# Order of key and value tiles, x transfers and query weight requests in the input projection of a decoder layer on eight cores

## The chip, the cores and the metric

The kernel runs on all eight cores of one Trainium2 chip. The cores run the same program on their own share of the tokens (2048 each, with 2048 positions before them as context) and exchange nothing. The time is the device time of the slowest core, in microseconds (us). A core has five engines with a queue of instructions each: TensorE (PE, matrix products), VectorE (DVE), ScalarE (ACT), GpSimd (POOL) and SyncE (SP, which here only issues transfers). They meet only through semaphores. Transfers run on 16 DMA engines per core, which serve one queue for each engine that issues.

## The reference

A layer of a decoder on x (2 x 8192 x 1024): a parallel mixer, cross attention into 256 memory tokens, and a SwiGLU FFN, each behind an RMS norm and added to x. The mixer is what matters here:

```python
def parallel_mixer(xn, cos, sin, w_in, q_norm_g, k_norm_g, pool_w, pool_scale, w_out):
    proj = xn @ w_in                                 # (B,S,3072)
    q, k, v, u = jnp.split(proj, [Q_W, Q_W + KV_W, Q_W + 2 * KV_W], axis=-1)
    q = rope_partial(rms_norm(q, q_norm_g), cos, sin) * (HEAD_DIM ** -0.5)
    k = rope_partial(rms_norm(k, k_norm_g), cos, sin)
    ...   # three dilated window attentions over k and v, merged
    pooled = pool_mixer(u, pool_w, pool_scale)
    return jnp.concatenate([attn, pooled], axis=-1) @ w_out
```

`w_in` has 512 columns for k, 512 for v, 512 for u and 1536 for q.

## The kernel before

A core's tokens are 32 tiles of 128: tiles 0 to 15 are the context, of which only k and v are needed, tiles 16 to 31 its own, of which q (three units) and u are needed too. A **unit** is one tile times 512 columns: eight matmuls (one for each 128 rows of the contraction) into one PSUM bank. `UNITS` is the order of the units: k of tiles 0 to 3, v of tiles 0 to 3, then k, v of tile 4, k, v of tile 5, and so on; banks go round five at a time for the context. Each engine walks the same list; the place in it is called a **slot**, and what an engine does in a slot is written out by hand:

- TensorE: when a tile is new, `gram(T)` (L440: x times itself, whose diagonal gives the row's sum of squares; it waits for `row_sum(T-1)`, as both use one bank), then `unit(s)` (L431; it waits until the bank's last unit was read), then `turn(p)` (L455, four transposes) of the key unit five slots back, if that was one.
- VectorE: `normed` of the key unit two slots back (L1161: PSUM times the inverse root into qs, which has three buffers, so it waits for `turn(p-3)`), `reduce` of the key unit one slot back (L1151), `turned` of the unit six slots back (L1178: transposed keys into KT), then `row_sum(T)` if the tile is new (L1135, L1140), then its part of `scale_w` (L1117).
- ScalarE: of the unit one slot back `square` (L847) for a key or `evict` (L876) for a value; `inverse` (L854, L856) for a key; then `row_rms(T)` if the tile is new (L830, L833), then `scale_w` (L806) and `load_w` (L819).
- GpSimd: `rope` of the key unit two slots back (L1430 to L1437), `load_x` (L1396, x from f32 to bf16 on the way), its part of `scale_w` (L1411), and the convolution's matrices.
- SyncE: the first four halves of weights (L1558), then `store_v(T)` (L1562) as each value tile is evicted: 128 KB to HBM in pieces of 256 bytes, since the attention reads v in another order later.

Weights come in halves of 1 MB (`w_in_t`, `load_w(n)`): n = 0, 1 for k, 2, 3 for v, 4 to 9 for q, 10, 11 for u. They land in one of four buffers `wst`, and `scale_w(n, ks)` turns them with the norm's gain to bf16, shared between ScalarE, VectorE and GpSimd. Halves 2 and 3 are scaled in slot (3, k), half 4 + i in slot (8 + i, v). A half is asked for once its buffer was scaled away: 4 to 7 in slots (4, k) and (5, k), 8 to 11 in slots (9, k) to (12, k), all by ScalarE. x comes in the transfers of `X_LOADS`: tiles 0, 1, 2 and 3, then fours, from tile 20 twos; the first five (up to tile 11) are asked for at the start, 12 to 15 at tile 5, 16 to 19 at tile 9.

An evicted value tile lies in one of eight buffers `vst`; the eviction of tile T waits from T = 8 on until the store of tile T - 8 has landed:

```python
                    if T >= 8:
                        act.wait_ge(l_vst[v_buffer(T)], v_stores(v_buffer(T), T))
```

After the projections come the attention (its values read from HBM), the output projection, cross attention and the FFN; the change touches none of these.

Of the kernel before, what the change touches and what calls it, by code (L numbers as in the profile page):

```python
# [22 lines left out]
C_CQS, C_EPS = 34, 35  # L23
# [10 lines left out]

UNITS = [(_T, "k") for _T in range(4)] + [(_T, "v") for _T in range(4)]
for _T in range(4, 32):
    if _T < 16:
        UNITS += [(_T, "k"), (_T, "v")]  # L40
    else:
        UNITS += [(_T, "v"), (_T, "q0"), (_T, "q1"), (_T, "q2"), (_T, "k")]
        if _T == 16:
            UNITS += [(15, "u"), (16, "u")]
        elif _T < 28:
            UNITS += [(_T, "u")]
        elif _T == 31:
            UNITS += [(t, "u") for t in range(28, 32)]
# [21 lines left out]

PAIR_OF = {(T, ws[-1]): (T, ws) for T, ws in PAIRS}
SLOTS = NU + 5
X_LOADS = [(0, 1), (1, 1), (2, 2)] + [(4 * b, 4) for b in range(1, 5)] + [(T, 2) for T in range(20, 32, 2)]
X_OF = {T0 + t: i for i, (T0, n) in enumerate(X_LOADS) for t in range(n)}
W_ORDER = [0, 1, 3, 4, 5, 2]
W_COL = {"k": 0, "v": 1, "u": 2, "q0": 3, "q1": 4, "q2": 5}
# [86 lines left out]
def build_program():  # L163
# [25 lines left out]
    with es:  # L189
# [102 lines left out]
        def col(i):  # L292
            return cols[:, i:i + 1]
# [6 lines left out]
        def st(base, i, n=1):  # L300
            return stat[:, base + i:base + i + n]
# [488 lines left out]
        def act_program(act):  # L790
# [29 lines left out]

            def row_rms(T):
                i = T % 4
                if T >= 4:
                    act.wait_ge(s_vst, T - 3)
                act.wait_ge(s_init, 3)
                if T < 17:
                    act.wait_ge(s_s0, T + 1)
                else:
                    act.wait_ge(s_ms, T - 16)
                act.activation(out=st(RR, i), in_=st(S0, i), func=AF.Ln, bias=col(C_EPS),  # L830
                               scale=1.0 if T < 17 else 1.0 / D).then_inc(s_rrl, 1)
                act.wait_ge(s_rrl, T + 1)
                act.activation(out=st(RR, i), in_=st(RR, i), func=AF.Exp, scale=-0.5).then_inc(s_rr, 1)  # L833

            def row_square(T):
                i = T % 4
# [32 lines left out]
            def evict(u):  # L869
                T, what = u  # L870
                act.wait_ge(s_unit, UNIT[u])
                act.wait_ge(s_rr, T + 1)
                if what == "v":
                    if T >= 8:
                        act.wait_ge(l_vst[v_buffer(T)], v_stores(v_buffer(T), T))
                    act.activation(out=vst[v_buffer(T)], in_=psb[unit_bank(UNIT[u] - 1)], func=AF.Copy,  # L876
                                   scale=st(RR, T % 4)).then_inc(s_vst, 1)
                else:
                    if T >= 18:
                        act.wait_ge(s_conv, min(T - 17, 16))  # L880
                    if T < 18:
                        act.wait_ge(l_vst[4 + T % 3], 32)
                    act.activation(out=ust[T % 3], in_=psb[unit_bank(UNIT[u] - 1)], func=AF.Copy,
                                   scale=st(RR, T % 4)).then_inc(s_ust, 1)

            def pool_in(T):
                act.wait_ge(s_conv, T - 15)
# [40 lines left out]
            for s in range(NU):  # L928
                T = max(t for t, _ in UNITS[:s + 1])
                slot_rest(s)  # L930
                if T > seen:
                    seen = T
                    row_rms(T)
                if UNITS[s][1] == "q0" and 17 <= T < 31 or UNITS[s] == (16, "u"):
                    row_square(T + 1)
                if UNITS[s] == (3, "k"):
                    scale_w(2, (1, 3))
                    scale_w(3, (1, 3))
                if UNITS[s][1] == "k" and T in (4, 5):
                    load_w(2 * T - 4)  # L940
                    load_w(2 * T - 3)
                if UNITS[s][1] == "k" and T in (9, 10, 11, 12):
                    load_w(T - 1)
                if s + 1 < NU and UNITS[s][1] == "v" and T < 16:
                    if T in W_SCALED:
                        scale_w(W_SCALED[T], (0, 2))
# [131 lines left out]
        def dve_program(dve):  # L1078
# [119 lines left out]
            for s in range(NU):  # L1198
                T = max(t for t, _ in UNITS[:s + 1])
                slot_rest(s)  # L1200
                if T > seen:
                    seen = T
                    row_sum(T)
                if UNITS[s] == (3, "k"):
                    scale_w(2, (0, 2))
                    scale_w(3, (0, 2))
                if UNITS[s][1] == "v" and T < 16:
# [177 lines left out]
        def pool_program(pool):  # L1385
# [15 lines left out]
            load_x(2)  # L1401
            load_x(3)
            load_x(4)

            def scale_w(n, ks):
                c, hf = W_ORDER[n // 2], n % 2
# [37 lines left out]
            for s in range(NU):  # L1444
                T = max(t for t, _ in UNITS[:s + 1])
                if T > seen:
                    seen = T
                    if T % 4 == 1 and 3 <= T // 4 + 2 < 6:
                        load_x(X_OF[4 * (T // 4 + 2)])
                    if T % 2 and 19 <= T <= 27:  # L1450
                        load_x(X_OF[T + 3])
                    if T == 18:
                        wload(mk16, mask_d[:, 0:256], l_mk16)
                        wload(mk4, mask_d[:, 256:1280], l_mk4)
                        wload(mk1_0, mask_d[:, 1280:2304], l_mk10)
                slot_rest(s)
                if UNITS[s][1] == "v" and T < 16:
                    if T in W_SCALED:
                        scale_w(W_SCALED[T], (3,))
# [95 lines left out]
        def sp_program(sp):  # L1555
# [17 lines left out]
            sp.dma_start(out=cols, in_=cols_d).then_inc(l_cols, 16)  # L1573
            load_w(0)
            load_w(1)
            sp.wait_ge(l_x[1], 16)
            load_w(2)
            load_w(3)
            for T in range(32):
# [220 lines left out]
```

## Time and profile before

| | |
|---|---|
| median of 3 runs | 1002.06 us (1001.91 to 1003.05) |
| the profiled execution | 1003.82 us |
| its span on the slowest core (core 3) | 1002.3 us |
| spans of the other cores | 991.5 to 1000.0 us |
| TensorE busy | 950.5 us, 95% of the span |
| VectorE, ScalarE, GpSimd busy | 402.6, 388.7, 244.0 us |
| mean granted TensorE clock of the cores | 0.993 to 0.995 |

The profile is of one execution. A page lists each engine's busy time, the chain of work that ended last and the costliest groups of instructions. A timeline row gives the start, the duration, the engine, the line of the kernel, the operation, what it writes from what it reads, how many instructions were merged, and in brackets how long the engine had stood before and what ended that. A row of the windows gives a stretch and in it each engine's busy time and count of instructions, then the granted TensorE clock, the share of the DMA engines and the rate. In a transfer row the last number is the median time from issue to landing in us. Times are from the start of the core's span. "arena" is the on-chip memory, "psall" PSUM, "v_scr" the stored values in HBM, "xt" x, "w_in_t" the weights of the input projection.

### The profile page before, as it was taken

The numbers are of one execution on the slowest core, as the hardware profiler recorded it, in microseconds if no ns is written. First come the engines' busy times: TensorE is split into PE (matmuls) and PEld (weight loads), VectorE is DVE, ScalarE is ACT, GpSimd is POOL, SyncE is SP. The second block draws the span as 40 slices with busy tenths as digits, with TensorE's granted clock in tenths as the row PEclk, the third lists the DMA queues.
The fourth block names the chain that finished last, engine by engine and source line by source line (L and its number), as shares of the span: only waits on it lengthen the run. The fifth ranks groups of instructions, "written<-read, shape, count | busy, mean of one in ns | idle before, by whom it ended". The sixth has DMA issues, their size and how long they took to land.

```text
span 1002.3 us, 16968 instructions; the slowest of 8 cores (991.5 to 1002.3 us)
## 1 busy us (share of the span) xinstructions
PE 950.5 (95%) x5632; PEld 474.0 (47%) x5632; DVE 402.6 (40%) x665; ACT 388.7 (39%) x727; POOL 244.0 (24%) x332
## 2 busy tenths in 40 slices
PE   4798999999988888999999999999999999999998
PEld 2354555555557764444444444444444444444443
DVE  5355555555636554666765212112421211221111
ACT  4357767776678761365762111112000111111000
POOL 2267454445620024324540300000000000010000
PEclk9799999999999999999999999999999999999999
DMA  9799354343188899000520553440585345547461
GB/s 198 146 257 259 82 103 87 79 75 74 41 203 147 203 271 231 13 1 6 95 44 0 92 87 63 70 84 11 110 136 112 56 71 84 84 74 126 94 135 55
DMA packets 68068, 104.29 MB, mean 104 GB/s; under 512 B 28304, under 2 KB 39312, under 8 KB 65808
## 3 DMA queue, kind: packets, MB, share of 16 engines
q0 software_dynamic: 28672, 50.99, 33.8%
q1 hardware_dynamic: 38016, 43.70, 15.1%
q10 hardware_dynamic: 1296, 8.52, 2.6%
q8 instruction: 48, 0.79, 0.3%
q14 instruction: 36, 0.29, 0.1%
HBM read 141.60 MB, written 12.58 MB: 154 GB/s over the span
## 4 chain that ended last, share of the span: by engine, by line
PE 85%; DMA 4%; issue 4%; DVE 3%; ACT 3%; ACTq 0%; DVEq 0%; POOL 0%; SPq 0%; POOLq 0%
PE psall L431 18%; PE psall L773 15%; PE psall L750 15%; PE psall L740 15%; PE psall L581 5%; PE psall L645 3%; PE psall L592 2%; PE psall L547 2%; PE psall L529 2%; PE psall L551 2%; DMA arena<-masks 2%; DMA arena<-w_in_t 2%; PE psall L455 2%; PE psall L609 1%; DMA arena<-xt 1%
## 5 line engine op out<-in xcount | busy, mean ns | idle before, releaser
L431 PE MATMUL psall<-arena 128*128 128x512 bf16 x1032 | 238.8, 385 | 8.1 <-DVE arena L1117 7.2
L750 PE MATMUL psall<-arena 128*128 128x512 bf16 x704 | 166.3, 379 | 1.8 <-DVE arena L1308 1.8
L740 PE MATMUL psall<-arena 128*128 128x512 bf16 x704 | 166.3, 379 | 0.0
L1370 DVE TENSOR_TENSOR arena<-arena,psall 128x512 bf16<-128x512 f32 x88 | 60.5, 688 | 242.8 <-PE psall L750 239.8
L773 PE MATMUL psall<-arena 128*128 128x512 bf16 x704 | 152.4, 379 | 3.6 <-DVE arena L1370 2.2
L431 PEld LDWEIGHTS psall<-arena 128*128 128x128 bf16 x1032 | 98.6, 98 | 118.7 <-issue 14.2
L1073 ACT ACTIVATE arena<-psall 128x512 f32<-128x512 f32 x88 | 52.5, 597 | 254.1 <-PE psall L740 254.0
L773 PEld LDWEIGHTS psall<-arena 128*128 128x128 bf16 x704 | 68.6, 98 | 87.4 <-issue 5.0
L750 PEld LDWEIGHTS psall<-arena 128*128 128x128 bf16 x704 | 68.8, 98 | 85.1 <-issue 2.3
L740 PEld LDWEIGHTS psall<-arena 128*128 128x128 bf16 x704 | 68.9, 98 | 83.0
L1489 POOL TENSOR_TENSOR arena<-arena 128x512 bf16<-128x512 f32 (+1 forms) x72 | 71.8, 1015 | 127.9 <-PE psall L609 57.8
L1151 DVE TENSOR_REDUCE arena<-arena 128x4 f32<-128x512 bf16 x80 | 54.6, 684 | 70.8 <-ACT arena L847 70.4
L1387 POOL DMA_DIRECT2D arena<-w_gu_t x22 | 16.5, 752 | 256.1 <-PE psall L750 248.4
L1359 DVE TENSOR_TENSOR arena<-psall,arena 128x512 f32<-128x512 f32 x32 | 22.1, 692 | 123.3 <-PE psall L773 123.3
L1161 DVE TENSOR_TENSOR arena<-psall,arena 128x512 bf16<-128x512 f32 x80 | 52.3, 687 | 37.6 <-ACT arena L856 23.7
L1260 DVE TENSOR_TENSOR arena<-psall,arena 128x512 f32<-128x512 f32 x64 | 44.0, 689 | 51.1 <-PE psall L581 37.1
L581 PE MATMUL psall<-arena 128*128 128x512 bf16 x256 | 59.2, 379 | 0.6 <-DVE arena L1260 0.6
L1430 POOL TENSOR_TENSOR arena<-arena 128x256 f32<-128x256 bf16 (+1 forms) x48 | 28.2, 588 | 123.9 <-DVE arena L1161 123.9
L847 ACT ACTIVATE arena<-psall 128x512 bf16<-128x512 f32 x80 | 47.6, 596 | 25.7 <-PE psall L431 22.7
L1266 DVE SCALAR_TENSOR_TENSOR arena<-arena 128x512 bf16<-128x512 f32 (+1 forms) x72 | 56.4, 835 | 0.0
L969 ACT ACTIVATE arena<-psall 128x1024 bf16<-128x1024 f32 x48 | 48.0, 1020 | 13.1 <-PE psall L529 13.0
L1233 DVE TENSOR_TENSOR arena<-arena 128x1024 bf16<-128x1024 bf16 x48 | 33.1, 692 | 35.2 <-ACT arena L969 31.7
(119 smaller groups left out, 948.8 us busy)
## 6 DMA issues: line engine op xcount, KB each, us to landing
arena<-w_gu_t POOLq DMA_DIRECT2D x22, 1024.0 KB, 8.7
arena<-w_d_t POOLq DMA_DIRECT2D x8, 1408.0 KB, 14.9
arena<-w_in_t ACTq DMA_DIRECT2D x8, 1024.0 KB, 13.0
arena<-xr SPq DMA_DIRECT2D x4, 2048.0 KB, 19.4
outT<-arena SPq DMA_DIRECT2D x32, 256.0 KB, 3.8
arena<-xn SPq DMA_DIRECT2D x15, 512.0 KB, 5.4
arena<-w_in_t SPq DMA_DIRECT2D x4, 1024.0 KB, 11.8
arena<-xt POOLq DMA_DIRECT2D x4, 1024.0 KB, 27.3
```

Source lines behind the costliest of these rows:

```text
L431: ins = pe.matmul(psb[bank], lhsT=xs(T, kc), rhs=wch[c][:, kc * 512:(kc + 1) * 512], start=kc == 0, stop=kc == 7)
L581: ins = pe.matmul(bank, lhsT=wout[:, kc * 1024 + oc * 128: kc * 1024 + oc * 128 + 128], rhs=src, start=kc == 0, stop=kc == 7)
L740: ins = pe.matmul(psb[2 + (2 * n) % 4], lhsT=w[:, kc * 512 + fl * 128: kc * 512 + fl * 128 + 128], rhs=hnh[:, kc * 1024 + t2 * 512: kc * 1 ...
L750: ins = pe.matmul(psb[3 + (2 * n) % 4], lhsT=w[:, kc * 512 + 256 + fl * 128: kc * 512 + 256 + fl * 128 + 128], rhs=hnh[:, kc * 1024 + t2 * ...
L773: ins = pe.matmul(psb[on % 2], lhsT=wdn[m % 2][:, f * 256 + ol * 128: f * 256 + ol * 128 + 128], rhs=actv[f][:, t2 * 512:(t2 + 1) * 512], ...
L969: act.activation(out=Pt[u % 4], in_=psall[:, b0 * 512:(b0 + 2) * 512], func=AF.Exp, scale=float(128.0 ** 0.5)).then_inc(s_exp, 1)
L1073: act.activation(out=sgb[n % 2], in_=psb[2 + (2 * n) % 4], func=AF.Silu).then_inc(s_sg, 1)
L1151: dve.tensor_reduce(out=st(SQ, (p % 4) * 8 + j * 4, 4), in_=sqb1[(n - 1) % 2].rearrange("p (h d) -> p h d", h=4), axis=mybir.AxisListType. ...
L1161: dve.tensor_tensor(out=ap2(qs[p % 3], 0, 128, j * 512, [[128, 4], [1, 128]]), in0=ap2(psb[bank], 0, 128, 0, [[128, 4], [1, 128]]), in1=ap ...
L1266: dve.scalar_tensor_tensor(out=dst_, in0=src, scalar=col(gcol + kc), in1=rsd[i % 2][:, 0:n], op0=ALU.mult, op1=ALU.mult).then_inc(s_nrm, 1)
L1370: dve.tensor_tensor(out=actv[f][:, t2 * 512:(t2 + 1) * 512], in0=sgb[n % 2], in1=psb[3 + (2 * n) % 4], op=ALU.mult).then_inc(s_act, 1)
L1489: pool.tensor_tensor(out=rsq[kc][:, 0:n], in0=src, in1=src, op=ALU.mult).then_inc(s_nsq, 1)
```

## The change

The keys of tiles 0 to 7 now stand in front of the values of tiles 0 to 7. x of tiles 4 to 7 comes in two transfers of two tiles. Only tiles 0 to 7 of x are asked for at the start (still five transfers); 8 to 11 are asked for in slot (6, k), 12 to 15 in slot (4, v). SyncE asks for the halves 2 and 3 when x of tiles 2 and 3 has landed, before when that of tile 1 had. They are scaled in slot (7, k). Halves 4 and 5 are asked for in slot (1, v), 6 and 7 in slot (3, v). The inverse roots of the rows (RR) get eight columns in place of four, as eight tiles now wait for their eviction, and `row_rms` waits for the eviction eight tiles back.

```diff
-UNITS = [(_T, "k") for _T in range(4)] + [(_T, "v") for _T in range(4)]
-for _T in range(4, 32):
+UNITS = [(_T, "k") for _T in range(8)] + [(_T, "v") for _T in range(8)]
+for _T in range(8, 32):
...
-X_LOADS = [(0, 1), (1, 1), (2, 2)] + [(4 * b, 4) for b in range(1, 5)] + [(T, 2) for T in range(20, 32, 2)]
+X_LOADS = [(0, 1), (1, 1), (2, 2), (4, 2), (6, 2)] + [(4 * b, 4) for b in range(2, 5)] + [(T, 2) for T in range(20, 32, 2)]
...
             def row_rms(T):
-                if T >= 4:
-                    act.wait_ge(s_vst, T - 3)
+                if T >= 8:
+                    act.wait_ge(s_vst, T - 7)
...
-                act.activation(out=st(RR, i), in_=st(S0, i), func=AF.Ln, bias=col(C_EPS),
+                rr = st(RR, T % 8)
+                act.activation(out=rr, in_=st(S0, i), func=AF.Ln, bias=col(C_EPS),
...
-                act.activation(out=st(RR, i), in_=st(RR, i), func=AF.Exp, scale=-0.5).then_inc(s_rr, 1)
+                act.activation(out=rr, in_=rr, func=AF.Exp, scale=-0.5).then_inc(s_rr, 1)
...
-                if UNITS[s] == (3, "k"):
+                if UNITS[s] == (7, "k"):
                     scale_w(2, (1, 3))
                     scale_w(3, (1, 3))
-                if UNITS[s][1] == "k" and T in (4, 5):
-                    load_w(2 * T - 4)
-                    load_w(2 * T - 3)
+                if UNITS[s] in ((1, "v"), (3, "v")):
+                    load_w(UNITS[s][0] + 3)
+                    load_w(UNITS[s][0] + 4)
...
-                if UNITS[s] == (3, "k"):
+                if UNITS[s] == (7, "k"):
                     scale_w(2, (0, 2))
                     scale_w(3, (0, 2))
...
-                    if T % 4 == 1 and 3 <= T // 4 + 2 < 6:
-                        load_x(X_OF[4 * (T // 4 + 2)])
+                    if T in (9, 13):
+                        load_x(X_OF[T + 7])
...
                 slot_rest(s)
+                if UNITS[s] == (6, "k"):
+                    load_x(X_OF[8])
+                if UNITS[s] == (4, "v"):
+                    load_x(X_OF[12])
...
-            sp.wait_ge(l_x[1], 16)
+            sp.wait_ge(l_x[2], 16)
             load_w(2)
             load_w(3)
```

## Rows read from the trace of the kernel before

**Rows 1.** The page, the chain that ended last, by engine.
```profile
PE 85%; DMA 4%; issue 4%; DVE 3%; ACT 3%; ACTq 0%; DVEq 0%; POOL 0%; SPq 0%; POOLq 0%
```
**Rows 2.** Timeline of TensorE, core 3, 25 to 39 us.
```profile
28.43 1.86 PE L431 MATMUL psall<-arena 128*128 128x512 bf16 x4 [3.68 <-DVE arena L1117]
33.03 5.28 PE L431 MATMUL psall<-arena 128*128 128x512 bf16 x12 [2.74 <-DVE arena L1117]
```
**Rows 3.** Windows of 1 us, core 3: PE, PEld, DVE, ACT, POOL, clock, DMA, GB/s.
```profile
28.00:29.00 1.00, 0.57 (x2) 0.35 (x3) 0.68 (x2) 1.00 (x2) 0.00 (x0) 0.63 1.01 285
...
38.00:39.00 1.00, 1.00 (x8) 0.65 (x7) 0.20 (x1) 0.54 (x1) 0.00 (x0) 0.75 0.13 23
```
**Rows 4.** Timeline of all engines, core 3, 20 to 25 us.
```profile
20.70 0.58 ACT L847 ACTIVATE arena<-psall 128x512 bf16<-128x512 f32 x1
...
23.27 0.60 ACT L847 ACTIVATE arena<-psall 128x512 bf16<-128x512 f32 x1
...
24.57 0.28 DVE L1135 SCALAR_TENSOR_TENSOR arena<-psall,arena 128x128 bf16<-128x128 f32 x1
```
**Rows 5.** The same timeline, 38 to 40 us.
```profile
38.11 0.58 PE L455 MATMUL psall<-arena 128*128 128x128 bf16 x4
...
38.80 0.69 DVE L1161 TENSOR_TENSOR arena<-psall,arena 128x512 bf16<-128x512 f32 x1 [3.80 <-PE psall L455]
39.40 0.48 DVE L1178 TENSOR_SCALAR arena<-psall,arena 128x512 bf16<-128x512 bf16 x1
```
**Rows 6.** The same timeline, 75 to 77 us.
```profile
75.70 0.48 DVE L1178 TENSOR_SCALAR arena<-psall,arena 128x512 bf16<-128x512 bf16 x1
...
76.09 0.28 DVE L1135 SCALAR_TENSOR_TENSOR arena<-psall,arena 128x128 bf16<-128x128 f32 x1
...
76.53 0.61 PE L440 MATMUL psall<-arena 128*128 128x128 bf16 x8 [0.71 <-DVE arena L1135]
```
**Rows 7.** Timeline of TensorE, core 3, 54 to 59 us.
```profile
54.57 0.61 PE L440 MATMUL psall<-arena 128*128 128x128 bf16 x8
55.02 3.62 PE L431 MATMUL psall<-arena 128*128 128x512 bf16 x16
58.47 0.39 PE L455 MATMUL psall<-arena 128*128 128x128 bf16 x4
58.70 0.61 PE L440 MATMUL psall<-arena 128*128 128x128 bf16 x8
```
**Rows 8.** Timeline of ScalarE, core 3, at 28 us: half 2.
```profile
27.78 1.33 ACT L806 ACTIVATE arena<-arena 128x512 bf16<-128x512 f32 x2 [1.54 <-DMA arena<-w_in_t]
```
**Rows 9.** Timeline of ScalarE, core 3, 62 to 77 us.
```profile
62.47 0.60 ACT L847 ACTIVATE arena<-psall 128x512 bf16<-128x512 f32 x1
...
71.11 0.67 ACT L876 ACTIVATE arena<-psall,arena 128x512 bf16<-128x512 f32 x1
...
76.10 0.67 ACT L876 ACTIVATE arena<-psall,arena 128x512 bf16<-128x512 f32 x1
```
**Rows 10.** Transfers, core 3: stores issued at 41 and at 52 us.
```profile
v_scr<-arena SPq DMA_DIRECT2D x1, 128.0 KB, 2.1
...
v_scr<-arena SPq DMA_DIRECT2D x1, 128.0 KB, 29.0
```
**Rows 11.** Transfers, core 1: the store issued at 52 us.
```profile
v_scr<-arena SPq DMA_DIRECT2D x1, 128.0 KB, 14.3
```
**Rows 12.** Queues, core 3, 40 to 44 us: packets, MB, share (q1: SyncE's).
```profile
q1 hardware_dynamic: 1056, 0.26, 28.2%
```
**Rows 13.** Queues, core 3, 60 to 64 us (q10: ScalarE's, the weights).
```profile
q10 hardware_dynamic: 191, 1.35, 96.1%
q1 hardware_dynamic: 189, 0.05, 5.4%
```
**Rows 14.** Queues, core 1, 52 to 57 us, x moving on q0 beside them.
```profile
q10 hardware_dynamic: 136, 0.98, 58.0%
...
q1 hardware_dynamic: 131, 0.03, 5.1%
```

More of the change, by code:

```diff
@@ L876, in evict @@
                     act.activation(out=vst[v_buffer(T)], in_=psb[unit_bank(UNIT[u] - 1)], func=AF.Copy,
-                                   scale=st(RR, T % 4)).then_inc(s_vst, 1)
+                                   scale=st(RR, T % 8)).then_inc(s_vst, 1)
                 else:
@@ L883, in evict @@
                     act.activation(out=ust[T % 3], in_=psb[unit_bank(UNIT[u] - 1)], func=AF.Copy,
-                                   scale=st(RR, T % 4)).then_inc(s_ust, 1)
+                                   scale=st(RR, T % 8)).then_inc(s_ust, 1)
             def pool_in(T):
@@ L1403, in pool_program @@
             load_x(4)
+            assert X_LOADS[5] == (8, 4)
             def scale_w(n, ks):
```

## The prediction

> **What bounds the kernel now.** I read the page first: TensorE is busy nearly throughout and carries 85% of the chain that ended last [rows 1]. So a microsecond that TensorE stands in the projection stage is one of the whole, and the change touches only the stage's first 100 us. The timeline of TensorE shows two holes there: after the keys of tile 3 it stands 3.68 us until the first half of the value weights is scaled, runs four matmuls, and stands 2.74 us for the second half [rows 2]. The windows show the granted clock: 0.63 in the microsecond after the first hole, back to full inside the one from 38 [rows 3]. The twelve matmuls after the second hole take 5.28 us, 0.44 each, where sixteen later take 3.45 (rows at 55.02 and 58.47), 0.216 each [rows 2, 7]. So holes and clock cost 6.4 + some 3.6 = 10.0 us: what the change can win at most. Tile 8 begins at 58.70 [rows 7].
>
> From there on the projections are bound elsewhere: TensorE waits at `gram` for VectorE's row sum, 0.71 us at tile 12 [rows 6]. The step is 4.99 us a tile, eviction to eviction [rows 9], against TensorE's 4.13 (54.57 to 58.70) [rows 7]: ScalarE squares, scales query weights, evicts v, and the row sum comes behind it. I call this the ScalarE chain; its square of k8 starts at 62.47 [rows 9].
>
> **The change, part by part.**
>
> *Weights and x.* The value weights are asked for when x 2 and 3 have landed instead of x 1, but x 8 to 11 no longer stand in front. They were scaled from 27.78 on [rows 8] and at 32.4 (just before the 33.03 of [rows 2]); even 3 us later they are in time, since eight key tiles cannot end before 35. x 4 to 7 land before their grams by the same easing. I cost this at nothing; cover: 5 us and more.
>
> *The eight key tiles: a lockstep.* `normed(p)` on VectorE waits for `turn(p-3)` (L1158: qs has three buffers). For keys in a row, `turn(p-3)` stands in TensorE's slot p+2, behind `unit(p+2)`, and `normed(p)` in VectorE's slot p+2, ahead of `reduce(p+1)` and `row_sum(p+2)`, for which `gram(p+3)` waits. Before shows the wait once, with no gram behind it: `normed(3)` stood 3.80 us and started when the turn at 38.11 had ended [rows 5]. After, it closes a ring in slots 5, 6 and 7. Steps: gram 0.45, unit 1.73, turn 0.23 [rows 7]; turn's end to normed 0.11 (38.69 to 38.80; start to start it is turn + 0.11), each long VectorE step 0.60 [rows 5]; turned to row sum 0.39, row sum to the next gram 0.44 [rows 6].
> - Slots 4 and 5 start as ScalarE and VectorE allow: square to square is 2.57 us [rows 4]. From the row sum of tile 3 at 24.57 [rows 4]: gram(4) 25.0; row_sum(4) 27.5, gram(5) 27.9, k5, turn(0) to 30.3.
> - Slot 5's VectorE part: 0.11 + 0.60 + 0.60 + 0.44 = 1.75: gram(6) at 32.1. Slot 6: 2.41 + 0.11 + 3 x 0.60 (turned comes in; its last step 0.39) + 0.44, that is 4.5: gram(7) 36.6. Slot 7: turn(2) ends 39.0, row_sum(7) at 40.7.
> - Then the value weights, which lay ready for 10 us, are scaled only now: `scale_w` stands in slot (7, k) on ScalarE behind `row_rms(7)`: 41.55, four activations of 0.665 (1.33 for two [rows 8]) to 44.2. v0's last matmul starts at 44.3, v0 ends at 44.6.
> - Seven more value units 12.1 and turns 3 to 7 1.1: tile 8 at 57.9.
>
> So TensorE is 0.8 us earlier than 58.70, plus 0.45 for two turns that before stand behind 58.70: 1.2 of the possible 10.0. The ScalarE chain gains more: nothing hangs on k7 any more, square(k8) starts right behind k8, at 60.3 instead of 62.47: 2.2 earlier. As the chain decides up to tile 16 (TensorE's waits there give it room to follow), the stage would end **2.2 us** earlier. Clock: TensorE stands 2.9 us before v0, less than the 3.68 of [rows 2]; bounds 0 and 2.7 us (half of the 5.4 from 33.03 to its return [rows 2, 3]); I take 0.
>
> *The v stores.* This is the price I expect. `evict(T)` of v on ScalarE waits from T = 8 on for the store of v(T-8) (L875). Before, v0 to v3 were stored from 36.4 to 43, with the DMA engines nearly free: 2.1 us from issue to landing [rows 10]. v5, issued at 52, took 29.0, on core 1 14.3 [rows 10, 11]; it was needed 35 us later. After, all eight are stored between 47.6 and 59, every 1.95 us, and the four halves of query weights are asked for at 47.7, 48.2, 50.1 and 50.6, x 12 to 15 at 50.8, and x 16 to 19 at 58, when v7 is done, as POOL has nothing else to do. Needed: v0 at 63.9, v1 at 68.9, v2 at 73.9 (evictions at 71.11 and 76.10 [rows 9], less 2.2; v0 5.0 ahead).
>
> How fast is a store? A queue alone moved 1056 of its packets, two stores, in 4 us [rows 12]. Next to the weights both queues moved the same number, 189 and 191 in 4 us: 47 per us [rows 13]. With x as third, 131 and 136 in 5 us: 27 per us [rows 14]. So the engines take a packet of each in turn, though a store's packet holds 0.25 KB and a weight's 7 (0.26 MB in 1056, 1.35 in 191). A store is 528 packets: 2, 11 or 20 us.
> - v0: ahead of the weights, lands at 50 to 51. In time.
> - v1: issued 49.5, moves from 51.5; 2 us at 47, then (x) 434 packets at 27, 16 us: 69.6. Late by 0.7.
> - v2 follows it. By 53.5 w 4 to 7 (4 x 128 rows of 8 KB) have moved 165 packets, the other 347 take 13 us at 27: 66.4. w 8, asked for at 65, runs on to 71.1; w 9, asked for at 71, moves from about 76 (an estimate: beside x) to 80.7. x 12 to 19 (1024 packets from 53.5) runs all the time. So v2 moves 40 packets by 71.1; in the pause of the weights, beside x alone, I take 60 per us (between 47 and 264, and near 47), 294 by 76; 127 by 80.7; the last 67 by 81.8. Late by 7.9 in all, v1's 0.7 within it.
> - While ScalarE waits it asks for no further weights; the backlog drains and v3 to v7 pass at up to 264 per us. No further wait.
> Bounds: v2 moved at 27 per us all the way lands at 89, a wait of 15; if the weights start 5 us after they are asked for, v1 and v2 slip ahead, v3 needs 20 us from 53, and the first one late is v4 (89 against 83.9): 5 us. And nothing, if stores pass unhindered. I take 7.9, the value between, since the equal packet counts are the plainest rows in this part.
> By the Trainium skill ("DMA: Bandwidth & Descriptors", section "Queues, rings and completion order") an engine drains a whole packet, typically 9 to 17 descriptors, of one ring before it switches; the 33 descriptors that a store has on each engine would then pass in a few turns. By that rule v1 and v2 would be in time and the kernel 2.2 us faster, not 5.7 slower. The trace shows packets of 0.25 KB in equal number with the others and stores that take 14 to 29 us, so the measurement speaks against it.
>
> *Rest.* The waits taken out of `row_rms` and the eight RR columns never bind: the value was evicted long before. Loads x 16 and 20 keep their places. A stall of 8 us lets the clock fall again; TensorE is then a tile ahead of the chain and can give back 3 us, so I add nothing.
>
> **The sum.** -2.2 + 7.9 = +5.7 us in the profiled execution of before, which took 1003.82 us around a span of 1002.3. The median of its runs is 1002.06, 1.8 below it; on that the sum gives 1007.8, or 1008.
>
> **Rivals.**
> - *Stores pass in time* (whatever the mechanism, one-packet turns not deciding): -2.2, 1000. For it: before, no eviction ever waited for a store, and v5 on core 1 took half the time of core 3. Against: what made room there, a pause between the requests for weights, is what the change fills.
> - *No lockstep, full gain*: 10.0 less the 2.7 us of scaling by ScalarE in front of v0, so -7.5: 994.5. Against it stands the 3.80 us row; only a wait that I misread would free it.
> - *Gain eaten by the clock*: stores in time, but TensorE falls to 1.2 GHz before v0 and takes 2.7 us back: +0.5, 1002.5. For it: busy only half of slots 5 to 7.
> - *Other side, larger*: v1 and v2 both at 27 per us, or stores lagging as on core 3 (29.0 against 14.3 [rows 10, 11]): 15 - 2.2, 1015. From what point: if v2 lands after 76, the change loses.
> That the values wait for their weights as before is excluded by 10 us.
>
> **How the numbers follow.** A measurement of this kernel tells 0.2% (2 us) from nothing. Store wait: 0.60, own range 1004 to 1015, all slower. Stores in time: 0.18, half of it faster by over 0.2%, half within. Clock: 0.14, within. Full gain: 0.08, faster. So faster 0.17, same 0.23, slower 0.60. The range 999.5 to 1015 leaves out the full gain and the worst store waits.
>
> **What would show it.** In the changed profile: `normed` (L1161) waiting for the turn three times between 30 and 40, grams 4.5 us apart; v0 starting near 42 with matmuls 0.67 apart; tile 8's gram at 58 +- 1; stores of v1 and v2 with 15 to 30 us to landing; ScalarE standing before an eviction (L876) of v9 or v10 for several us, the releaser a DMA to v_scr, and TensorE standing behind it near 80. I am wrong if no eviction waits (then 1000), or if grams 5, 6 and 7 follow at 2.5 us (then 994.5).

## The result

The changed kernel takes 1018.49 us (median of 4 runs, 1015.24 to 1020.52) against 1001.98 us (1001.77 to 1003.05) for the kernel before in the same comparison: ratio 1.0156, 95% interval 1.0135 to 1.0176. It is slower by 16.5 us; forecast were 1008 and a range up to 1015. The profiled execution took 1015.24 us; its slowest core is core 1, span 1013.7 us. Before, the slowest was core 3, so where a figure depends on the core I compare core 1 with core 1, or means over all eight.

All of it is there by tile 16: 16.0 us in the mean of the cores (95.25, now 111.25), and still 16.0 at the end of the projections. Means over the eight cores, in us, of the start of tile 8's and of tile 16's `gram`, of the end of the last projection unit, and of the span (e1 to e11 are the kernels of the next section):

| kernel | gram(8) | gram(16) | last unit | span | median | ratio to before [95%] |
|---|---|---|---|---|---|---|
| before | 58.2 | 95.25 | 284.6 | 995.4 | 1001.98 | |
| changed | 61.3 | 111.25 | 300.6 | 1009.9 | 1018.49 | 1.0156 [1.0135, 1.0176] |
| e1_vst16 | 60.6 | 96.25 | 291.2 | 999.8 | 1005.40 | 1.0066 [1.0040, 1.0092] |
| e2_qs6 | 53.97 | 102.0 | 291.4 | 999.65 | 1007.76 | 1.0080 [1.0043, 1.0116] |
| e3_both | 53.9 | 89.8 | 284.5 | 994.05 | 999.88 | 0.9991 [0.9965, 1.0018] |
| e4_store1k | 60.6 | 97.8 | 289.2 | 998.1 | 1004.81 | 1.0053 [1.0030, 1.0076] |
| e5_order | 60.4 | 106.95 | 296.3 | 1005.1 | 1011.52 | 1.0081 [1.0061, 1.0102] |
| e6_both_pw | 53.8 | 89.96 | 279.3 | 988.2 | 993.56 | 0.9905 [0.9887, 0.9924] |
| e7_earlyw | 61.3 | 101.1 | 290.5 | 998.8 | 1008.45 | 1.0059 [1.0025, 1.0093] |
| e8_before_qs6 | 57.5 | 94.5 | 283.85 | 993.3 | 999.35 | 0.9967 [0.9951, 0.9984] |
| e9_all | 55.1 | 90.3 | 279.7 | 990.15 | 997.85 | 0.9938 [0.9918, 0.9958] |
| e10_before_pw | 59.0 | 96.0 | 285.4 | 995.4 | 1001.43 | |
| e11_vst16_pw | 60.9 | 97.1 | 286.7 | 996.1 | 1002.67 | 1.0005 [0.9986, 1.0024] |

The kernel before had medians of 1000.52, 1003.12 and 1003.44 us beside e1 to e4, e5 to e8, and e9 to e11; each ratio is to the executions beside it. Medians and ratios leave out executions in which a whole die ran at a lower clock (four of the six of e2, two of the ten of e9, two of the four of e10, one each of e4, e5 and e11), so those of e2, e5 and e10 rest on two executions.

**The chain of waits.** The page of the changed kernel, first by engine (the line that answers to [rows 1], DMA there 4%), and the trace's chain between 30 and 115 us on core 1 (start, length, what):

```profile
PE 84%; DMA 8%; DVE 3%; issue 2%; ACT 1%; SPq 0%; ACTq 0%; DVEq 0%; POOLq 0%
...
52.75 0.70 ACT arena L877
53.51 38.83 DMA v_scr<-arena
92.58 0.43 issue
```

One transfer carries 38.83 us of the chain: the store of v2, issued behind its eviction at 52.75 and landed only when the eviction of v10 starts, at 92.43.

**The eight keys.** Timeline of TensorE, changed kernel, core 1 (columns as in the rows of before: start, duration, engine, line, operation, count, time stood before and what ended it):

```profile
28.85 1.89 PE L431 MATMUL psall<-arena 128*128 128x512 bf16 x8
...
32.71 0.61 PE L440 MATMUL psall<-arena 128*128 128x128 bf16 x8 [1.74 <-DVE arena L1136]
...
37.40 0.61 PE L440 MATMUL psall<-arena 128*128 128x128 bf16 x8 [2.13 <-DVE arena L1136]
37.84 3.45 PE L431 MATMUL psall<-arena 128*128 128x512 bf16 x8
41.09 0.55 PE L455 MATMUL psall<-arena 128*128 128x128 bf16 x4
44.48 0.38 PE L431 MATMUL psall<-arena 128*128 128x512 bf16 x1 [2.84 <-DVE arena L1118]
45.12 3.15 PE L431 MATMUL psall<-arena 128*128 128x512 bf16 x7 [0.27 <-ACT arena L806]
...
79.47 1.01 PE L440 MATMUL psall<-arena 128*128 128x128 bf16 x8 [5.64 <-DVE arena L1136]
...
97.86 1.01 PE L440 MATMUL psall<-arena 128*128 128x128 bf16 x8 [8.22 <-DVE arena L1136]
...
112.67 0.61 PE L440 MATMUL psall<-arena 128*128 128x128 bf16 x8
```

Grams 5, 6 and 7 start at 28.41, 32.71 and 37.40. The eight matmuls of k7 take 3.45 us where those of k5 take 1.89, and those of v0 3.15 and more. The two holes of [rows 2] (3.68 and 2.74, core 3) have become four smaller ones (1.74, 2.13, 2.84, 0.27), and two large ones came in at 79 and 97. VectorE on the same core shows the ring: ahead of v0 three `normed` (now L1162) wait for a turn, in place of the single one of [rows 5]. Two more follow (2.73 and 0.64 us, at 48.65 and 50.96) with no gram close behind them.

```profile
31.07 0.69 DVE L1162 TENSOR_TENSOR arena<-psall,arena 128x512 bf16<-128x512 f32 x1 [2.55 <-PE psall L455]
...
35.37 0.69 DVE L1162 TENSOR_TENSOR arena<-psall,arena 128x512 bf16<-128x512 f32 x1 [2.55 <-PE psall L455]
...
41.75 0.69 DVE L1162 TENSOR_TENSOR arena<-psall,arena 128x512 bf16<-128x512 f32 x1 [4.23 <-PE psall L455]
...
48.65 0.69 DVE L1162 TENSOR_TENSOR arena<-psall,arena 128x512 bf16<-128x512 f32 x1 [2.73 <-PE psall L455]
```

The windows of 2 us (stretch, PE, PEld, DVE, ACT, POOL, granted clock, DMA share, GB/s) show the granted clock at 1.00, then at the lower of its two levels (1.2 of 2.4 GHz) in k7 and again in v0:

```profile
36.00:38.00 2.00, 0.60 (x9) 0.57 (x10) 1.41 (x6) 1.01 (x5) 1.51 (x4) 1.00 0.00 0
38.00:40.00 2.00, 2.00 (x7) 0.76 (x5) 0.00 (x0) 0.47 (x1) 1.03 (x2) 0.50 0.31 16
...
46.00:48.00 2.00, 2.00 (x6) 0.68 (x5) 0.00 (x0) 1.29 (x3) 0.00 (x0) 0.50 0.04 6
```

**The stores.** Timeline of ScalarE, changed kernel, core 1 (ACTq: a transfer asked for by ScalarE), answering to [rows 9]:

```profile
44.25 2.56 ACT L806 ACTIVATE arena<-arena 128x512 bf16<-128x512 f32 x4
...
50.61 0.69 ACT L877 ACTIVATE arena<-psall,arena 128x512 bf16<-128x512 f32 x1
50.74 0.82 ACTq L819 DMA_DIRECT2D arena<-w_in_t  x2
...
64.23 0.60 ACT L848 ACTIVATE arena<-psall 128x512 bf16<-128x512 f32 x1 [0.79 <-PE psall L431]
...
74.05 0.69 ACT L877 ACTIVATE arena<-psall,arena 128x512 bf16<-128x512 f32 x1 [6.36 <-DMA v_scr<-arena]
...
79.93 0.69 ACT L877 ACTIVATE arena<-psall,arena 128x512 bf16<-128x512 f32 x1 [0.77 <-DMA v_scr<-arena]
...
92.43 0.69 ACT L877 ACTIVATE arena<-psall,arena 128x512 bf16<-128x512 f32 x1 [7.39 <-DMA v_scr<-arena]
...
97.44 0.67 ACT L877 ACTIVATE arena<-psall,arena 128x512 bf16<-128x512 f32 x1
```

The evictions of tiles 8, 9 and 10 stand 6.36 + 0.77 + 7.39 = 14.52 us for a store; none did before. On the eight cores they stand 3.9 to 7.4, 0.3 to 1.6 and 6.5 to 8.5 us, in all 12.15 to 15.27, mean 13.8. On core 1 the chain is already late before the first of them: its square of k8 starts at 64.23, against 61.71 on core 1 before. 2.5 and 14.5 make 17.0 of the 17.7 us by which core 1's gram(16) is later (94.98, now 112.67). From 92.43 on the step is 5.0 us again, that of [rows 9].

Queues, changed kernel, core 1 (packets, MB, share of the 16 engines; q10 ScalarE's, q1 SyncE's, q0 GpSimd's), windows of 2 us from 52, 66, 74 and 90 us, answering to [rows 13, 14]:

```profile
q10 hardware_dynamic: 54, 0.44, 74.6%
...
q10 hardware_dynamic: 56, 0.40, 52.1%
q0 software_dynamic: 51, 0.10, 42.0%
q1 hardware_dynamic: 54, 0.01, 5.2%
...
q0 software_dynamic: 169, 0.28, 94.4%
q1 hardware_dynamic: 168, 0.04, 15.6%
...
q1 hardware_dynamic: 1533, 0.38, 86.2%
```

With three queues at work each moves about 27 packets per us, as in [rows 14]. Beside x alone, from 72 to 78 us, the stores move 77 to 120 per us, again as many as x (154 beside 151, 168 beside 169, 239 beside 239 in 2 us each). v0's store was asked for at 51.37, yet at 52 to 54 only the weights move; the first of its packets are recorded after 56. Once ScalarE stands for v10, asks for no more weights, and x has nearly ended, the backlog runs at 767 packets per us.

### The profile page after: what moved, and what is told of

It is laid out like the page before. It is cut to its first block, busy times and chain, and to the rows that moved or that the text cites. A ratio compares the mean times of both kernels' runs of the same rounds, so it can differ in the third digit from the quotient of the medians.

```text
span 1013.7 us, 16965 instructions; the slowest of 8 cores (1005.1 to 1013.7 us)
## 1 busy us (share of the span) xinstructions
PE 952.5 (94%) x5632; PEld 474.0 (47%) x5632; DVE 402.4 (40%) x665; ACT 388.5 (38%) x727; POOL 244.3 (24%) x333
## 4 chain that ended last, share of the span: by engine, by line
PE 84%; DMA 8%; DVE 3%; issue 2%; ACT 1%; SPq 0%; ACTq 0%; DVEq 0%; POOLq 0%
PE psall L431 19%; PE psall L750 15%; PE psall L740 15%; PE psall L773 13%; PE psall L581 5%; DMA v_scr<-arena 4%; PE psall L645 3%; PE psall L592 2%; PE psall L547 2%; PE psall L529 2%; PE psall L551 2%; DMA arena<-w_d_t 2%; PE psall L455 2%; PE psall L609 1%; DMA arena<-masks 1%
## 5 line engine op out<-in xcount | busy, mean ns | idle before, releaser
L1371 DVE TENSOR_TENSOR arena<-arena,psall 128x512 bf16<-128x512 f32 x88 | 60.4, 687 | 242.9 <-PE psall L750 239.8
L1388 POOL DMA_DIRECT2D arena<-w_gu_t x22 | 16.5, 753 | 255.8 <-PE psall L750 248.1
L1162 DVE TENSOR_TENSOR arena<-psall,arena 128x512 bf16<-128x512 f32 x80 | 52.2, 686 | 45.4 <-ACT arena L857 23.5
## 6 DMA issues: line engine op xcount, KB each, us to landing
arena<-w_in_t SPq DMA_DIRECT2D x4, 1024.0 KB, 11.9
```

Source lines behind the costliest of these rows:

```text
L1162: dve.tensor_tensor(out=ap2(qs[p % 3], 0, 128, j * 512, [[128, 4], [1, 128]]), in0=ap2(psb[bank], 0, 128, 0, [[128, 4], [1, 128]]), in1=ap ...
L1371: dve.tensor_tensor(out=actv[f][:, t2 * 512:(t2 + 1) * 512], in0=sgb[n % 2], in1=psb[3 + (2 * n) % 4], op=ALU.mult).then_inc(s_act, 1)
```

## The experiments

My theory: two independent losses. (A) From tile 8 on evictions wait for stores whose small packets take turns with those of weights and x. (B) The keys in a row close a ring over the three `qs` buffers, which delays grams 6, 7 and v0 and lets the clock fall. Rivals: the stores are slow for their bytes or because the weights were asked for just ahead of them; the ring costs nothing, the clock alone does.

**e1_vst16: no eviction of the first sixteen tiles waits for a store.** Eight more buffers lie in memory that is free until the queries of tile 16 are turned; that step now waits for their stores, and no such wait shows on any core. Line numbers in this and the other experiments are shifted by a few.

```diff
-    return T % 8 if T < 16 else T % 4
+    return T if T < 16 else T % 4
...
+        vst += [view(SLAB[i // 4] + (16 + i % 4) * KB, 512, BF16) for i in range(8)]
...
-                    if T >= 8:
+                    if T >= 16:
                         act.wait_ge(l_vst[v_buffer(T)], v_stores(v_buffer(T), T))
```

> The changed kernel with sixteen buffers for evicted values of the context, one per tile, so that no eviction of tiles 8 to 15 waits for a store. Theory A (the waits for stores are the loss, 13.9 us as the mean of the cores in the changed kernel's profile, and the lockstep of the keys with the lowered clock costs the rest): ScalarE never waits for v_scr, gram of tile 16 comes 13 to 15 us earlier, about 2 to 3 us behind the kernel before, median 1003 to 1005. Rival B (the transfers as a whole are late, the eviction is only where it shows): halves 5 to 8 of the weights or x 16 to 19 are then waited for instead, 5 us or more, median above 1009.

The waits are gone on every core and gram(16) comes 15.0 us earlier (111.25 to 96.25). So (A) costs 15 us there. But only 9.4 of them are left at the end of the projections (300.6 to 291.2), and the kernel is still 0.66% slower than before. The timeline of VectorE of e1, core 1, shows one reason, a wait that takes the old one's place:

```profile
103.69 0.69 DVE L1218 TENSOR_TENSOR arena<-arena 128x512 bf16<-128x512 f32 x1 [5.23 <-DMA arena<-pool_w_t]
```

The convolution's weights (`pool_w_t`) are asked for by SyncE at its T = 8, so they stand in the same queue behind all the stores. Their reader stood 3.4 to 7.2 us on the eight cores. In the changed kernel the 14 us of store waits had hidden that.

**e2_qs6: no ring.** `qs` gets six places for the context's keys (`normed(p)` waits for `turn(p-6)`), in halves of the same buffers that are unused then.

```diff
+def q_half(p):
+    return 512 * (p % 6 // 3) if p < 16 else 0
...
-                if p >= 3:
+                if 6 <= p < 16:
+                    dve.wait_ge(s_tr, p - 5)
+                elif p >= 16:
                     dve.wait_ge(s_tr, p - 2)
```

> The changed kernel in which the keys of the context use qs in halves, six buffers in place of three, so that the normed keys don't wait for the turn three tiles back. Theory A (lockstep): grams 4 to 7 follow at 2.6 us, tile 8's gram comes 8 to 10 us earlier, near 52, and the clock stays full before it; but the waits for stores stay, longer by what compute is earlier, so the median gains only 0 to 4 us: 1014 to 1018. Rival (the gain is kept): the whole 8 to 10 us arrive, median 1008 to 1010. Rival (the lockstep is not what parts the grams): grams 6 and 7 stay 4.3 to 4.7 us apart.

Timeline of TensorE of e2, core 1:

```profile
31.71 0.61 PE L445 MATMUL psall<-arena 128*128 128x128 bf16 x8
...
34.77 0.61 PE L445 MATMUL psall<-arena 128*128 128x128 bf16 x8 [0.50 <-DVE arena L1141]
35.21 1.89 PE L436 MATMUL psall<-arena 128*128 128x512 bf16 x8
...
38.14 0.38 PE L436 MATMUL psall<-arena 128*128 128x512 bf16 x1 [0.82 <-DVE arena L1123]
38.79 2.21 PE L436 MATMUL psall<-arena 128*128 128x512 bf16 x7 [0.27 <-ACT arena L811]
```

Grams 5 to 6 and 6 to 7 are 2.66 and 3.06 us apart instead of 4.30 and 4.69, the hole before v0 is 0.82 instead of 2.84 us, and k7 takes 1.89 us on all eight cores. Tile 8 comes 7.3 us earlier (61.3 to 53.97). The store waits stay (6.85 to 14.2 us a core, mean 11.9), as the stores and their needs moved together. So (B) is real, and nearly all of what its cure frees arrives: gram(16) and the last unit come 9.2 us earlier than in the changed kernel, and the ratio falls from 1.0156 to 1.0080. I had expected the store waits to grow and swallow most of it (1014 to 1018 us); they didn't, and the rival written down beside it (the gain is kept, 1008 to 1010) is what came. What is left above the kernel before is (A).

**e3_both: the edits of e1 and e2.**

> Both: sixteen value buffers and six key buffers on top of the change. Theory A: the full gain of the new order, 1001.98 - 7 to 8 = 994 to 995. Rival B (transfers late as a whole): with compute 8 us earlier ScalarE or VectorE waits for halves 5 to 7 of the weights, asked for only after the keys, and the median stays at 998 to 1004.

gram(16) at 89.8 is 21.5 us earlier than in the changed kernel; the two gains, 15.0 and 9.2, add up but for 2.8 us. The end of the projections, 284.5, is that of the kernel before, and so is the time (0.9991). The 994 to 995 us that I had expected were missed: VectorE's wait for `pool_w_t`, which I had not thought of, is there on all cores, 3.8 to 7.2 us.

**e4_store1k: the same bytes, a quarter of the pieces.** Values of tiles 0 to 7 are stored as whole rows of 1 KB and brought into the attention's order by four later copies from HBM to HBM.

```diff
+                if T < 8:
+                    sp.dma_start(out=v_row[T * 128:(T + 1) * 128], in_=vst[v_buffer(T)]).then_inc(l_vst[v_buffer(T)], 16)
+                    return
...
+                if T == 20:
+                    for b in range(8):
+                        sp.wait_ge(l_vst[b], 32)
+                    for h in range(4):
+                        sp.dma_start(out=v_dram[h, 0:1024, :], in_=v_row[:, h * 128:(h + 1) * 128]).then_inc(l_vrow, 16)
```

> The changed kernel in which the values of tiles 0 to 7 are stored as rows of 1 KB in place of four pieces of 256 bytes, and brought into the layout that the attention reads by four transfers in HBM at tile 20. Same bytes, a quarter of the packets. Theory C (each queue gets one packet in turn, so a store's time is its number of packets): a store beside the weights takes a quarter, the waits at the evictions of tiles 8 and 10 fall from 14 to 0 to 3 us, median 1003 to 1007. Rival (the engines are shared by bytes, or SyncE's queue is behind the others whatever it carries): the waits stay above 10 us, median 1013 or more.

No eviction waits on any core, and gram(16) is at 97.8, with eight buffers as in the changed kernel. Queues of e4, core 1, 56 to 58 us:

```profile
q10 hardware_dynamic: 79, 0.57, 96.6%
q1 hardware_dynamic: 61, 0.06, 8.8%
```

The counts are of the same size as before, and the store now moves 0.06 MB in them where the changed kernel's moved 0.01 (37 packets against 69 of the weights in the same window). It is the number of packets, not the bytes, that made the stores late. That excludes the first rival. VectorE waits for `pool_w_t` here too, 2.5 to 5.6 us; the last unit, at 289.2, carries that.

**e5_order: the first weights asked for one slot later,** halves 4 and 5 in slot (2, v), 6 and 7 in slot (4, v).

```diff
-                if UNITS[s] in ((1, "v"), (3, "v")):
+                if UNITS[s] in ((2, "v"), (4, "v")):
+                    load_w(UNITS[s][0] + 2)
                     load_w(UNITS[s][0] + 3)
-                    load_w(UNITS[s][0] + 4)
```

> The changed kernel with halves 4 and 5 asked for in slot (2, v) and 6 and 7 in slot (4, v), one value tile (some 2 us) later, so that the store of v0 is issued ahead of the first weights and not half a us behind them. Theory A (the waits come from the place in the queues: v0 stood behind the weights because ScalarE issues load_w while the eviction still runs): the wait at the eviction of tile 8, 3.9 to 7.4 us, goes; those of tiles 9 and 10 stay, together 7 to 10 us; gram of tile 16 at 104 to 108 us as the mean of the cores (111.2 in the changed kernel). Rival (only the sum of the backlog counts): the sum of the waits stays at 13 to 15 us.

Tile 8's eviction waits 1.3 to 4.65 us instead of 3.9 to 7.4, where I had expected no wait, and on six cores tile 9's now waits 4.2 to 6.8 us. The sum is some 11 us instead of 13.8, gram(16) 106.95. That is a part, not the loss. As a test of the order it is weaker than meant: v0 and v1 are evicted back to back, and on core 1 ScalarE still issued the first half's request (49.73) before v0's eviction had ended (50.16) and its store was asked for (50.23). What requests wholly behind the first store would do stays open.

**e6_both_pw: e3, and the convolution's weights asked for ahead of the stores.**

```diff
             load_w(3)
+            sp.wait_ge(s_ang, 2)
+            sp.dma_start(out=psc, in_=psc_d).then_inc(l_psc, 16)
+            sp.dma_start(out=pwf, in_=pw_d).then_inc(l_pwf, 16)
             for T in range(32):
                 store_v(T)
-                if T == 8:
...
```

> The change with sixteen value buffers and six key buffers, and the two transfers for poolw (pool_s_b, pool_w_t) asked for by SyncE ahead of all stores and not behind the store of tile 8. Theory A (with the store waits gone, VectorE waits 3.8 to 7.2 us for pool_w_t, and that ate the lead of 5.5 us at tile 16): no such wait, the last projection unit ends at 279 us as the mean of the cores (284.6 before), median 995 to 997. Rival (the lead is lost in the attention's loads or elsewhere behind the projections): the projections end 5 us earlier but the median stays within 2 us of before.

993.56 us (992.66 to 995.73), ratio 0.9905: the fastest of all, faster than the kernel before by 9.5 us. The wait for `pool_w_t` is gone on all cores, and gram(16), 89.96, as in e3; the end of the projections comes 5.2 us earlier than in e3 (284.5 to 279.3). The windows of e6, core 1, show what the clock does without the ring:

```profile
36.00:38.00 2.00, 1.49 (x10) 0.70 (x8) 1.71 (x6) 0.81 (x5) 1.35 (x4) 1.00 0.17 14
38.00:40.00 2.00, 1.41 (x5) 0.48 (x5) 2.00 (x5) 2.00 (x5) 0.47 (x1) 1.00 0.86 128
```

The holes before these stretches and in them are 0.50 and 0.82 us, and the granted clock stays at 1.00, where in the changed kernel it stood at 0.50 from 38 on, after holes of 1.74 and 2.13 us. Of the 9.5 us 5.3 are there by the end of the projections. In the mean of cores and executions the span is 6.9 us shorter than that of the kernel before beside it, so a part of the 9.5 is that the slowest core lies less far above the others; where the rest arises I did not trace.

**e7_earlyw: query weights into the idle time of the DMA engines,** halves 4 and 5 in slot (4, k), 6 and 7 in slot (0, v), nothing else changed.

```diff
-                if UNITS[s] in ((1, "v"), (3, "v")):
-                    load_w(UNITS[s][0] + 3)
-                    load_w(UNITS[s][0] + 4)
+                if UNITS[s] == (4, "k"):
+                    load_w(4)
+                    load_w(5)
+                if UNITS[s] == (0, "v"):
+                    load_w(6)
+                    load_w(7)
```

> The changed kernel with halves 4 and 5 asked for in slot (4, k), where the DMA engines stood idle, and 6 and 7 in slot (0, v); nothing else. Theory A (too much is asked for between 50 and 63 us while the engines idle from 32 to 39 and 46 to 50): two of the four halves are out of the way, v0 to v2 pass sooner, the waits for stores fall from 14 to 3 to 8 us, median 1005 to 1011. Rival (the stores are slow whatever is in flight): waits stay above 12 us.

The waits fall to 0 on cores 0, 4 and 6, to 1.7 us on core 3, and stay at 7 to 8.5 us on the other four; mean 4. gram(16) comes 10.2 us earlier than in the changed kernel (101.1). Fewer weight packets beside the stores, shorter waits (3 to 8 us were expected): once more (A), by moving the other side. Why four cores hardly wait and four do isn't shown.

**e8_before_qs6: e2's edit on the kernel before.**

> The kernel before with the six key buffers alone. Theory A (the wait for the turn costs only where a gram stands behind it; before it does not): the normed keys of tile 3 no longer wait 3.8 us, tile 8's gram stays at 58.2 us as the mean of the cores, median within 0.2% of before. Rival (the buffers help by themselves): 2 us or more faster, and then the gain of the both-kernels is not the order's.

gram(8) moves from 58.2 to 57.5, and the last unit from 284.6 to 283.85. The 3.80 us of [rows 5] cost at most 0.7 us there, and the steps between grams 4, 5, 6, 7 are those of before. The waits are of like length in both kernels (3.80 against 2.55, 2.55 and 4.23 us); they cost much only where a gram stands behind them. That supports (B): keys in a row make the wait harmful, not the three buffers as such. But the time was expected within 0.2% and is 3.3 us shorter (ratio 0.9967, clear of 1), more than the 2 us at which I had written that the buffers help by themselves. In the mean of cores and executions it is 1.2 us. So up to 3.3 of e6's 9.5 us may belong to the key buffers and not to the new order; where they arise behind the projections isn't shown.

**e9_all: e6 and e7's early requests.**

> The change with sixteen value buffers, six key buffers and the early poolw transfers, and halves 4 and 5 of the weights asked for in slot (4, k), 6 and 7 in slot (0, v). Theory A (with no wait for a store left, ScalarE's chain decides and the requests don't matter): the same as without the early requests, 993 to 995, ratio 0.989 to 0.993. Rival (the backlog still costs something): 2 us or more faster than that.

0.9938, gram(16) 90.3: not better than e6, and a little worse than expected (0.989 to 0.993). The requests that ScalarE issues in slot (4, k) put 1 us on the step from gram 5 to gram 6 (3.64 instead of 2.66), and there was no wait left for them to shorten.

**e10_before_pw: the earlier convolution weights alone, on the kernel before.**

> The kernel before with the poolw transfers asked for early and nothing else. Theory A: before, VectorE found pool_w_t just landed (97.9 us against 98.2), so nothing is gained, within 0.2% of before. Rival (the early transfers gain by themselves, or cost by delaying the value weights): 2 us or more either way.

gram(16) 96.0, last unit 285.4, mean span 995.4, against 95.25, 284.6 and 995.4: no gain, since nobody waited for them. It has no ratio; its two executions took 1000.73 and 1002.12 us. Sixteen value buffers on the kernel before were not run; no eviction waits for a store there on any core. e6's gain over e3 is thus the removal of a wait that e3 has and the kernel before has not.

**e11_vst16_pw: no store wait, no wait for the convolution's weights, the ring left in.**

> The change with sixteen value buffers and the early poolw transfers, but three key buffers: the lockstep is all that is left of the losses. Theory A: tile 16's gram at 96 us as the mean of the cores, 1 us behind before, and the last projection unit at 285 to 286, median 1001 to 1004. Against the same with six key buffers this prices the lockstep with its clock: 6 to 7 us. Rival (the lockstep is hidden once the stores are out of the way): 996 or less.

1.0005, gram(16) 97.1, last unit 286.7. Against e6, which differs by the ring alone, that is 7.1 us at gram(16), 7.4 at the last unit and 1.0% of the time (1.0005 against 0.9905). On core 1 gram 5 to gram 8 take 31.75 us here and 25.01 in e6; of the 6.7 us, 3.3 are in the two steps of the ring, 2.0 in the hole before v0 (2.83 against 0.82), and the last 1.4 mostly in matmuls at the lower clock (v0's last seven 3.10 us against 2.21).

## Why the prediction was wrong in size

The forecast was slower by 5.7 us through two terms, -2.2 for the ScalarE chain and +7.9 for the stores. e11 splits the measured +16.0 us at the last unit in the same way: +2.1 without any store wait (284.6 to 286.7), and 13.9 for the stores (286.7 to 300.6). Both terms were too low, by 4.3 and 6.0 us.

- *Right: sign and mechanism.* Evictions of v8 to v10 wait for stores, the releaser is the DMA to v_scr, TensorE stands behind it near 80, and nothing after v10 waits. The waits for v1 and v2 were nearly right in size: 0.3 to 1.6 and 6.5 to 8.5 us, against 0.7 and 7.2 (7.9 less 0.7). Their landings were not: 79.9 and 92.4 us on core 1, against 69.6 and 81.8. Everything had moved by some ten us, the needs too; what held is the gap between the two, 12.5 us against 12.2. Even within it the rate beside x alone, put at 60 packets per us, measured 77 to 120.
- *Failed: v0's store "ahead of the weights, lands at 50 to 51. In time."* It landed at 74. ScalarE asks for the weights while its eviction still runs (50.74, the eviction from 50.61), the store can be asked for only when that has ended (51.37), and its packets move only after 56. They then take turns with the weights and later x. Its eviction waits 3.9 to 7.4 us, mean 5.7, where I put 0: that is nearly the whole error of this term. I had taken the queue from the kernel before, where a store that finds no weights in front starts within a second microsecond and lands 2.1 us after it was asked for [rows 10], and I had put the requests of one slot in an order that the code doesn't enforce across engines. How much of the lag comes from that order stays open (e5 didn't reverse it).
- *Failed: "Clock: ... I take 0."* The hole before v0 was forecast at 2.9 and is 2.84 us. But TensorE had stood 1.74 and 2.13 us shortly before. On cores 1, 2 and 7 the lower clock began in k7 already (3.45, 3.13 and 3.05 instead of 1.89 us), on the others in v0. On core 1 that is 1.6 us in k7 and 0.9 in v0, close to the upper bound of 2.7 that I had written down and not used; on the five others it is 0.7 to 0.9 us, in v0 alone. My comparison, this hole against the 3.68 us of [rows 2], took one hole for the history of the engine.
- *Right: the ring.* Its steps were forecast at 4.2 and 4.5 and are 4.30 and 4.69 us (core 1; 4.30 and 4.69 also as means). *Failed: what it leaves of the gain.* Tile 8's gram was forecast at 57.9 on core 3, or 0.8 earlier than before; on core 3 it is 1.2 later (59.89), in the mean of the cores 3.1. Besides the clock, gram(7) starts at 37.40 instead of 36.6 (core 1). And at the lower clock v0 no longer keeps up with the scaling: its last seven matmuls take 3.15 us against 2.21 in e2 and end at 48.27, 1.5 us after ScalarE's last scaling (46.81), where I had 0.4 (44.6 behind 44.2). The ScalarE chain follows: +2.5 instead of -2.2 on core 1.
- *Right: "A stall of 8 us lets the clock fall again ... I add nothing."* The clock is at 0.50 after both long waits, and ScalarE's evictions keep their 5.0 us all the same, since TensorE is a tile ahead.
- *Right: x and the value weights at nothing.* None of the holes ends with a DMA of x or `w_in_t`.
- *Not seen: the transfers queued behind the stores.* `pool_w_t` stands in SyncE's queue behind them. It costs nothing in the changed kernel, but 4.5 us (e1 against e11, 291.2 to 286.7) as soon as the evictions no longer wait. What stands in the same queue behind the moved stores belonged in the reckoning too.
- *The rivals.* "Larger" (15 - 2.2, 1015) comes closest, with about the right size of the wait (13.8 in the mean), though by v0, not by v2 at 27 packets per us throughout. "No lockstep, full gain" is excluded by the timeline; with the ring taken out by edits, and the two waits behind it (e6), the time is 0.9905 of that before, 992.5 us on 1002.06, where 994.5 stood; that these are close is in part luck, as e6 holds what e8 shows of the buffers alone. "Gain eaten by the clock" was half right: the clock took 2.5 us on core 1 (some 1.3 in the mean of the cores), on top of the stores.
- *The packet rule.* The trace decides as the prediction did: 56, 51 and 54 packets of the three queues in 2 us though their sizes differ up to 30-fold (0.40 MB in 56, 0.01 in 54), e4's cut of the pieces to a quarter removed every wait, and from 62 to 64 us the counts of weights and stores lie within two packets of each other on all eight cores. The Trainium skill ("DMA: Bandwidth & Descriptors", section "Queues, rings and completion order") has an engine drain a packet of typically 9 to 17 descriptors of one ring before it switches. If a row counted here were one of those descriptors, the store's count should run ahead of the others', and it does not in these windows. It does elsewhere:

```profile
q10 hardware_dynamic: 61, 0.37, 89.8%
q1 hardware_dynamic: 212, 0.05, 23.9%
```

That is e2, core 1, 47 to 48 us. In the quarter of it from 47.25 the weights fall to 50% of the engines' time and the store moves 64 packets beside 14; perhaps some engines had no weights to move just then. So turns of one packet fit wherever all queues are busy on all engines, but this last step is argued and not shown.

## What to carry to other kernels

When a reordering bunches small-piece stores and bulk loads that used to be apart, count packets, not bytes: here queues at work side by side moved equal numbers, so a store of 528 pieces beside two others is a matter of 20 us, and its buffers have to last that long (sixteen instead of eight were enough here). Unrolling one kind of unit in a row turns a harmless buffer wait into a ring if the next unit's input stands behind that wait on the same engine; give the buffer as many places as the run needs. Both had to go, and the next wait in the same queue (the convolution's weights) as well, before the reordering paid: e1, e2 and e11, which lack one or two of the three, gain nothing on the kernel before; together, e6 gains 0.95%, of which the key buffers alone account for up to 0.33% (e8).

## What the runs showed of the hardware

A store issued behind a fresh request for weights started late. Queue of SyncE, kernel before, core 3, 37 to 38 us, the store asked for at 36.43:

```profile
q1 hardware_dynamic: 435, 0.11, 46.0%
```

and the changed kernel, core 1, 56 to 57 us, the store asked for at 51.37, 0.63 us after two halves of weights:

```profile
q10 hardware_dynamic: 41, 0.26, 95.9%
q1 hardware_dynamic: 16, 0.00, 1.8%
```

Between them lie a start within 1.6 us and one that takes 4.6 us or more, with no q1 packet in any window between. In e2, e5 and e7 the lag on core 1 was again 3 to 6 us. Why it grows isn't shown; the weights' own packets come at 15 to 39 per us in that time. A queue with a backlog moved 767 packets of 0.25 KB per us (986 in the microsecond from 91), nearly three times the 264 that I read from [rows 12], where the window held pauses; and the granted clock fell after holes of 1.74 and 2.13 us in a row on three cores and only after the third hole on five, so the same instruction stream can lose 1.6 us more on one core than on its neighbour. It isn't bound to the core: in e1 it was core 7, in e11 cores 5 and 6.
